# Preparing a decoder's value weights a stage earlier, stacking the short tile's high and low parts, and building the slot table from whole one-hot arrays

## The diff under test

Three edits, made together.

**Value weights.** The experts stage of layer 0 now loads both halves of the value weights (4 MB) into the raw buffers of w1 and w3 once the last expert's are converted, ahead of SP's stores of zeros. ACT makes the eight high pieces of half 0 after `hidden_high(last)` and ahead of `rows(last)`, those of half 1 behind it; DVE makes the sixteen low pieces after `hidden_low(last)`. All 8 MB of high and low parts stay in SBUF. `stage_values` loads no value weights; each tile is multiplied with both halves when it is there, and `transposes(t + 1)` stand between them. SP stores the first two tiles of h before it loads the head weights, whose high parts ACT makes behind the ninth tile. The first tile's split is cut in two so that its first four pieces can be multiplied earlier, and a throwaway Sqrt stands at the head of ACT's list. The short tile works on 64 rows.

**Short tile.** In `stage_project` and `stage_merge` the short tile's 64 low columns are written beside its 64 high ones, as one operand of 128 columns. Two terms (with the high and the low weights) take the place of three, 32 matmuls in place of 48; the product's lower 64 partitions are the low part's share, which ACT copies down and DVE adds with one more operation. The short tile is now the eighth, the last full tile the ninth. The loops of `stage_project` are written out.

**Slot table.** `hb` and `hr` hold all 18 picks. Three bulk DVE operations make them, ahead of the block table's operations, and PE makes its 18 matmuls behind one wait.

```diff
 stage_project
+    ORDER = list(range(TILES - 2)) + [TILES - 1, TILES - 2]
...
+                terms = ((zh, wh), (zl, wh), (zh, wl)) if t < TILES - 1 else ((zh, wh), (zh, wl))
...
+                    dve.tensor_tensor(zh[:, u, :, TAIL:], zT[:, :, t * P:NTOK], zh[:, u, :, 0:TAIL].bitcast(F32), ALU.subtract)\
...
+                dve.tensor_tensor(row, product[0:TAIL], row, ALU.add).then_inc(upper_ok, 1)
+                dve.wait_ge(upper_ok, 1 + ONE)
+                dve.wait_ge(lower_ok, 1 + ONE)
+                dve.tensor_tensor(row, tail[:, :, :].rearrange("p a n -> p (a n)"), row, ALU.add).then_inc(added, 1)
...
+                    act.activation(tail[:, :, :], py[u][TAIL:2 * TAIL, :, :], ACT.Copy).then_inc(lower_ok, 1)
...
 stage_route
+            pe.wait_ge(hot_ok, 1 + ONE)
+            for k in range(2):
+                for t in range(T):
+                    n = k * T + t
...
+                    mm = pe.matmul(pl[1][:, 256:256 + MBLK], hr[0:rows_in, n, :], hb[0:rows_in, n, :],
                                    start=(n == 0), stop=(n == 2 * T - 1))
...
+            tt(same[:, :, :], iota[:, 0:MBLK].unsqueeze(1).to_broadcast([P, 2 * T, MBLK]), per_pick(part_f[:, 0], MBLK),
+               ALU.is_equal)
+            dve.tensor_tensor(hb.rearrange("p (k t) b -> p k t b", k=2), same.rearrange("p (k t) b -> p k t b", k=2), tok,
+                              ALU.mult)
+            dve.tensor_tensor(hr[:, :, :], iota[:, 0:P].unsqueeze(1).to_broadcast([P, 2 * T, P]), per_pick(part_f[:, 1], P),
+                              ALU.is_equal).then_inc(hot_ok, 1)
             tt(cmpb[:, :, :], ends.unsqueeze(1).to_broadcast([P, MBLK + 1, NE]),
...
-                    dve.tensor_scalar(hr[:, n % 2, :], iota[:, 0:P], part_f[:, 1, k, t:t + 1], None, ALU.is_equal)
-                    dve.tensor_scalar(hb[:, n % 2, :], iota[:, 0:MBLK], part_f[:, 0, k, t:t + 1],
-                                      iota[:, P + t:P + t + 1], ALU.is_equal, ALU.mult).then_inc(hot_ok, 1)
...
 stage_experts
             load(2, NE - 1)
+            if R.next is not None:
+                for m in range(2):
+                    sp.wait_ge(lo_ok[m], NE + ONE)
+                    sp.dma_start(raw[m][:, :, :], A["w_v"][m]).then_inc(R.next.ready[m], 16)
...
+                def next_high(half):
+                    act.wait_ge(R.next.ready[half], 16)
+                    if half == 0:
+                        act.wait_ge(lo_ok[2], NE + ONE)
+                    for k in range(DK):
+                        act.activation(R.next.high[:, half, k], raw[half][:, k], ACT.Copy, scale=G.gcol[:, GAIN_KV, k:k + 1])\
+                            .then_inc(R.next.high_ok, 1)
+
+                next_high(0)
+                rows(last)
+                next_high(1)
...
             hidden_low(last)
+            if R.next is not None:
+                for n in range(2 * DK):
...
+                    dve.scalar_tensor_tensor(out=R.next.low[:, half, k], in0=raw[half][:, k], scalar=G.gcol[:, GAIN_KV, k:k + 1],
+                                             in1=R.next.high[:, half, k].bitcast(F32), op0=ALU.mult, op1=ALU.subtract)\
+                        .then_inc(R.next.low_ok, 1)
+                dve.wait_ge(R.next.low_ok, 2 * DK)
...
 stage_values
-            load(0)
+            keep(0)
+            keep(1)
             for q in range(2):
                 ring.load(sp, A, q)
-            sp.wait_ge(w_low, DK)
-            load(1)
...
+            act.wait_ge(warm, 1)
+            act.activation(st[:, 1, 0:1], st[:, 2, 0:1], ACT.Sqrt)
             for t in range(TILES):
                 square(t)
-                if t >= 1:
-                    x_high(t - 1)
-                if t < 2:
-                    for k in range(t * DK // 2, (t + 1) * DK // 2):
-                        weights_high(0, k)
                 root(t)
+                if t >= 2:
+                    evict(2 * t - 4)
+                x_high(t)
+                if t >= 2:
+                    evict(2 * t - 3)
...
             transposes(0)
             for t in range(TILES):
+                values(2 * t)
                 if t + 1 < TILES:
                     transposes(t + 1)
-                values(t)
-            for t in range(TILES):
-                values(TILES + t)
+                values(2 * t + 1)
...
 stage_merge
+    ORDER = list(range(TILES - 2)) + [TILES - 1, TILES - 2]
...
+                pairs = ((oh, wh), (ol, wh), (oh, wl)) if ORDER[m] < TILES - 1 else ((oh, wh), (oh, wl))
```

More of the change, by code:

```diff
@@ L464, in project @@
                 mm.then_inc(prod, 1)
[L466 to L471 removed]
+            for n in range(TILES):
+                project(n)
         @block.vector
         def _(dve):
[L475 to L479 removed]
@@ L1038, in _ @@
             hidden_high(last)
-            rows(last)
+            if R.next is None:
+                rows(last)
+            else:
+                def next_high(half):
[6 more added lines that the diff above has]
+                next_high(0)
+                rows(last)
+                next_high(1)
             act.wait_ge(stored, last * 16 + 16 + ONE)
@@ L1201, in layer_moe, with value_weights @@
     return R
+def value_weights(nc, R, X):
+    X.close()
+    R.next.low = R.next.sb("low", [P, 2, DK, VH], F32R)
+    R.next.high = R.next.sb("high", [P, 2, DK, VH], F32R)
+    R.next.close()
+    X.sb("room", [P, 2 * DK * DE + DE // P * D + 4 * DK * DE])
 def after(eng, sem, n):
@@ L1279, in _ @@
         def _(sp):
-            def load(half):
-                for n in range(2):
-                    ks = slice(n * DK // 2, (n + 1) * DK // 2)
-                    sp.dma_start(raw[:, ks], A["w_v"][half][:, ks]).then_inc(wv_ready[half * 2 + n], 16)
             def keep(t):
@@ L2031, in layer_attention, with above @@
     H.smask = H.c.sb("smask", [P, 2, SMP_KEYS])
+    over = Ctx(nc, "ho_")
+    def above():
+        assert H.c.used <= WEIGHTS
+        over.sb("rest", [P, WEIGHTS - H.c.used + 2 * DK * NTOK + 6 * DK * P])
+        return over
+    H.above = above
     stage_heads(nc, G, A, xh, xl, H, ring)
+    over.close()
     H.c.close()
     stage_merge(nc, G, A, H)
-    room.close()
     H.close()
```

394 lines of the change are left out of this document (207 added, 187 removed).

## The computation

```python
y = (b_gate * conv) @ w_out                       # layer 0, then x + y
k, v = jnp.split(rmsnorm(h, g) @ w_kv, 2, axis=-1)
...
expert = gi * EXPERTS_PER_GROUP + ei              # routing
slot = pad_start[se] + arange(n_assign) - start[se]
slot_tok = full((n_slots,), n_tok).at[slot].set(stok)
xs = t_pad[slot_tok].reshape(n_blocks, EXPERT_BLOCK, d)
...
y = merged_heads @ attn_w_o[0]                    # layer 1, then x + y
```

## The kernel as it stood

| | us |
|---|---|
| median of 3 runs | 2592.0 (2591.37 to 2593.44) |
| the profiled execution's own time | 2587.16 |
| its span, first to last instruction | 2584.9 |
| PE busy in the span | 2270.1 (88%) |
| DVE, ACT, POOL busy | 1326.6, 956.7, 559.2 |

### Profiler output for the unedited kernel

The page is one execution under the profiler, slowest core; times in us unless marked ns, Lnnn a source line. Parts: engine busy times, 40 slices in busy tenths (PEclk is TensorE's granted clock), DMA queues, the critical chain, the costliest instruction groups (busy, mean ns, idle before and its releaser), DMA issues. The chain is left out here.

```text
span 2584.9 us, 35767 instructions
## 1 busy us (share of the span) xinstructions
PE 2270.1 (88%) x12124; PEld 1984.7 (77%) x12125; DVE 1326.6 (51%) x1849; ACT 956.7 (37%) x1429; POOL 559.2 (22%) x309
## 2 busy tenths in 40 slices
PE   5999979659999996689999999994985899999980
PEld 4999967648888885478999999993765688888860
DVE  4445341555566851523555455544856455666545
ACT  4111121215456751320444444444112254565532
POOL 3423120222122220212222222112002221222213
PEclk8999989569999998799999999997995899999995
DMA  3111020527688965624234343446315355888556
GB/s 145 50 49 49 24 87 0 215 66 281 223 299 306 389 239 158 209 83 141 63 114 119 109 126 118 118 105 237 126 56 203 122 210 221 299 305 311 214 201 223
DMA packets 212777, 427.45 MB, mean 165 GB/s; under 512 B 34512, under 2 KB 87760, under 8 KB 209104
## 3 DMA queue, kind: packets, MB, share of 16 engines
q1 hardware_dynamic: 191920, 351.75, 39.2%
q0 software_dynamic: 12992, 47.19, 5.5%
q10 hardware_dynamic: 7776, 27.34, 2.6%
HBM read 351.25 MB, written 85.48 MB: 169 GB/s over the span
## 5 line engine op out<-in xcount | busy, mean ns | idle before, releaser
L1053 DVE TENSOR_TENSOR raw_low_w<-raw_w,raw_high_w 128x2048 fp32r<-128x2048 f32 x120 | 271.2, 2302 | 16.9 <-ACT raw_high_w L992 13.4
L1646 PE MATMUL hd_pj<-lb_xh,la_wh 128*128 128x384 f32 (+1 forms) x768 | 270.5, 352 | 6.0 <-PEq L1277 3.5
L1646 PE MATMUL hd_pj<-lb_xh,la_wl 128*128 128x384 f32 (+1 forms) x768 | 252.4, 329 | 0.0
L1646 PE MATMUL hd_pj<-lb_xl,la_wh 128*128 128x384 f32 (+1 forms) x768 | 251.8, 328 | 0.0
L1053 DVE TENSOR_TENSOR e_wl_w<-raw_w,e_wh_w 128x2048 fp32r<-128x2048 f32 x64 | 145.5, 2315 | 156.9 <-ACT e_wh_w L992 156.9
L992 ACT ACTIVATE raw_high_w<-raw_w 128x2048 fp32r<-128x2048 f32 x120 | 223.0, 1912 | 5.9 <-DMA raw_w<-in_expert_w 5.7
L915 POOL COPY e_xg<-e_xn 128x1024 f32<-128x1024 f32 x52 | 81.9, 1576 | 651.3 <-PE e_tp L936 643.8
L334 PE MATMUL cv_pp<-lx_xh,lx_wh 128*128 128x384 f32 (+1 forms) x576 | 188.4, 327 | 3.3 <-POOLq L51 3.3
L334 PE MATMUL cv_pp<-lx_xh,lx_wl 128*128 128x384 f32 (+1 forms) x576 | 188.2, 327 | 0.0
L334 PE MATMUL cv_pp<-lx_xl,lx_wh 128*128 128x384 f32 (+1 forms) x576 | 188.2, 327 | 0.0
L929 PE MATMUL e_py<-e_wh_w,e_hh 128*128 128x512 f32 x416 | 171.1, 411 | 14.4 <-DVE e_hl L1067 9.7
(11 more groups left out here) (253 smaller groups left out, 5074.6 us busy)
## 6 DMA issues: line engine op xcount, KB each, us to landing
raw_w<-in_expert_w SPq DMA_DIRECT2D x96, 2048.0 KB, 11.0
s_ys<-e_ys ACTq DMA_DIRECT2D x52, 512.0 KB, 6.0
s_ys<-e_zero SPq DMA_DIRECT2D x32, 512.0 KB
la_wr<-in_w_heads SPq DMA_DIRECT2D x32, 512.0 KB, 6.2
mg_og<-s_og SPq DMA_DIRECT2D x24, 520.0 KB, 4.9
h<-in_conv_w_in_t SPq DMA_DIRECT2D x7, 1536.0 KB, 6.1
s_rows<-r_rows SPq DMA_DIRECT2D x18, 512.0 KB, 2.6
s_og<-hd_ob SPq DMA_DIRECT2D x16, 520.0 KB, 6.1
```

Of the source, the lines that this page charges most:

```text
L1053: op = dve.tensor_tensor(wl[m][:, k, :], raw[m][:, k, :], wh[m][:, k, :].bitcast(F32), ALU.subtract)
L1646: mm = pe.matmul(pj[x % 2][:, 0:cn], w[:, q % 2, k, :], v[:, k, c0:c0 + cn], start=(k == 0 and m == 0), stop=(k == DK - 1 and m == 2))
```

## Expected

PE was taken as full but for a few stretches, chiefly waits in the values stage. Terms -7.3 - 6.2 - 31.2 = -44.7 gave 2542.5 profiled, 2547.3 for the median of runs; range 2543 to 2552.

## On the chip

Faster: a run takes 1.6% less time than it did.

The changed kernel takes 2547.6 us (median of four runs, 2542.6 to 2553.7) where the kernel before took 2591.7 beside it: ratio 0.9835, interval 0.9806 to 0.9864. The forecast was 2547.3. The profiled execution took 2542.62 with a span of 2538.8; the sum had given 2542.5. Measured again, beside new runs of the kernel before, it gave 2543.4, ratio 0.9832 (0.9803 to 0.9861). A total that fits can hide errors that cancel, so the stages come first. A stage here runs from its first instruction to the next one's (values and combine: from their first gather); I read these from the timelines of the profiles, one execution each.

A forecast was written before the change was run, and what follows sets the result against it.

The forecast's parts named there:

- Short tile: Project and merge: stacking drops 16 matmuls, 3.65 us less each; added copy and add hidden, uncovered 2.3 us a stage.
- Slot table: Both route stages: bulk one-hots take 4.1 us with gaps, 18 matmuls follow 0.205 apart; 3.1 us less each.
- End of the experts stage: Half 0's high pieces hide under PE's last matmuls; half 1's behind the store delay the first gather by 4.0 us.
- Start of the values stage: First gather 7.3 us without loads beside it (other end 11.25); first value matmul at 1043.2, not 1056.57.
- The matmuls: Values stage: 18 halves of 5.58 us, transposes 0.8 a set, five low-clock matmuls; -31.2 us, later start included.
- (b): Stronger, 2541: values stage gets project's and merge's 0.228 pitch, and half 1's preparation is free; chance 0.08.
- (a): Weaker, 2551 to 2557: slot-table matmuls stay 0.40 apart and the first gather takes 11.25 us; chance 0.16.
- (c): Experts stage: value weights land late, `rows(last)` waits on ACT; 20 us late gives 2567; chance 0.03.
- (c)'s aside: If the values stage kept its two passes, nothing but 13 us would be won.
- (d): Slower: low clock through the values stage's 432 matmuls, up to 85.3 us more, 2633; chance 0.02.
- DVE adds that wait for gathers in mid-stage: Values stage: listed among the signs that would show the forecast wrong; no size given.
- the 2 I allowed an untouched stage: Sign of a wrong forecast: any stage the change does not touch shifted by more than 2 us.

The follow-up runs named there:

- values_alone: The changed kernel with project, merge and the slot table taken back to the old code: 2555.4 us, ratio 0.9873.
- tails_table: The kernel before with only the short-tile edits in project and merge and the slot table: 2576.2 us, ratio 0.9943.
- covers_off: The changed kernel with the short tile last, both halves of value weights prepared behind the last row store, and no warm-up square root: 2554.4 us in one run.
- both_first: The changed kernel with both halves of the value weights prepared ahead of the last block's row copy: 2541.0 us, ratio 0.981.
- loads_beside: The changed kernel with 2.25 MB of loads issued by SP at the start of the values stage: 2544.7 us in one run.
- two_passes: The changed kernel with half 0 of all tiles, then half 1, and the second tile's transposes ahead of the first value matmul: 2564.1 us in one run.

## Afterwards

### Why the prediction was right, and where it was not

**Total and mechanism: right.** 2542.5 forecast for the profiled execution, 2542.6 measured. values_alone and tails_table show that each part brings about its share. That the totals agree within 0.3 us is luck: the four runs lie 11 us apart, and in the profiled one heads' +2.2 and the second experts stage's -1.9, neither of them in the sum, cancel.

**Short tile: right**, 3.65 forecast, 3.6 and 3.4 measured. The cover was priced too high: uncovered it costs 1.2, not 2.3, because the copy runs beside the first add.

**Slot table: right in kind, a little less in size.** The bulk operations took 0.76, 0.76 and 2.55 as worked out. The 18 matmuls took 4.35 and not 3.9: 0.233 apart, where the row of another shape had said 0.205. So 2.75 a stage, not 3.1. The clock ahead of it moves a stage by up to 6.5 us, and that the stages came out at -2.5 and -3.6 is luck in part: the two profiles happen to reach their last logits alike (49.3 and 49.4 us, 46.3 and 46.2).

**End of the experts stage: right**, +4.0 forecast, 8.53 us from store to gather against 8.45, and covers_off and both_first show both halves of the argument. What I did not ask is whether the cost was needed: ACT's 4.24 idle us ahead of the last row copy in the changed kernel take most of the second half's pieces, and both_first wins 3.5 of the 4.

**Start of the values stage: right**, each link within 0.9 us; the longer end for the first gather, 11.25, was for a gather with loads beside it, as loads_beside shows.

**The matmuls: two sizes off, in opposite ways.** Five low-clock matmuls were forecast and there were seven (up to 14 in other runs): +0.4. The pitch of 0.2325, "the values stage's own" in the case against rival (b), was not the stage's own: 0.2265, 18 x 0.14 = 2.5 us less. Transposes 0.9 instead of 0.8.

**The rivals.** (a) fell in both of its arms: the gather took 6.46, and unchained the 18 matmuls came 0.233 apart. (b) was half right: the pitch came, at 0.2265 lower than its 0.228, the free preparation did not. (c)'s aside, that with two passes kept nothing but 13 us would be won, was low: two_passes took 2564.1 beside 2589.3, 25 us less. (c) itself and (d) did not happen: ACT waited 4.24 us for PE after the first half, and the clock rose at the eighth matmul and stayed.

**What would have shown it wrong** had one bad item: "DVE adds that wait for gathers in mid-stage". They do, for 37.8 us, and nothing is lost. The item should have named PE's wait for rows. And heads moved by 2.2 us, more than the 2 I allowed an untouched stage; the other runs show that to be its spread.

### What to carry to other kernels

Ask of a hidden cost also whether there is idle time one instruction earlier: the change paid 4 us for standing behind a copy that was itself waiting 4.2, and 3.5 of them could be had back. Judge a wait by the engine that bounds the stage; the adds' 36 us of waiting were a loss before and slack after, with nearly the same number. And look for operations far longer than their like in a chain of small ones: 4.5 us where 0.17 is usual told of another engine, and moving that engine's work away took 7.8 us off the chain, of which 5.6 reached the length of each route stage.

### What the runs showed of the hardware that I had not expected

- In a route stage PE gets the high clock level for 7.1 us, for less or not at all, and runs at 0.50 for the rest although the profile has it busy throughout (24.2 of 24.2 us). The same code differs by up to 6.5 us a stage through this.
- 2.25 MB of loads issued 0.3 to 0.7 us ahead of the first indirect gather stretched it from 6.5 to 11.2 us, as much as 3 MB did.
- A 2 MB load issued 1.5 us before the first experts stage put 5.3 us, not 1.0, between two instructions of POOL of which neither uses its data; in the second experts stage the gap stayed 0.87.
- The same 24 matmuls of 128 x 512 take 5.44 us (the twelve profiles with the value weights prepared a stage earlier) or 5.58 us (the kernel before and tails_table) with the clock at its high level, and the chunk distance of the high part is not the cause.
